# Edge decays of the chunked scan: products and exponentials per chunk, or rows stored once and spread by loads

## The edit

The cumulative sums for all 32 heads, both directions and the 4 latent chunks are now made once, ahead of the groups, as 64 rows of 512 tokens (8 products of 32 columns of rates with a mask), raised by one exponential and stored to a tensor in DRAM by four transfers. In each chunk ScalarE's queue issues two loads in place of the exponential; each reads four rows of 128 tokens and writes them to 64 partitions. The four products on bank 4, `widen` and the tile `avb` are gone. The semaphores follow: `finish` waits for the loads, and `exps` issues them only where the buffer of `ef` is free, at the places where the exponential stood.

```diff
--- before.py
+++ after.py
@@ -202,7 +202,8 @@
         mw_full, mw_free = [sem(f"mw_full{i}") for i in range(2)], sem("mw_free")
         in_crow, crow_ready, row_dg, row_ps, row_ev = map(
             sem, ("in_crow", "crow_ready", "row_dg", "row_ps", "row_ev"))
-        avb_ready = sem("avb_ready")
+        rows_ps, rows_ready, rows_out = map(sem, ("rows_ps", "rows_ready", "rows_out"))
+        ef_full = [sem(f"ef_full{i}") for i in range(2)]
         res_ready, in_poolw = sem("res_ready"), sem("in_poolw")
         rms_ready, h_ready, tr_ps, ht_ready = map(sem, ("rms_ready", "h_ready", "tr_ps", "ht_ready"))
         dt_ps, dt_abs, dt_exp, a_ready, seg_ps, seg_exp, dec_ready = map(
@@ -278,7 +279,6 @@
         m_mat = x_res[:, 2, :].rearrange("p (b h l) -> p b h l", b=2, h=HPG)
         sq = x_res[:, 3, :].rearrange("p (o t) -> p o t", o=2)
         row_diag = h_t[:, 0:2, 0:512].rearrange("p b (j m) -> p b j m", j=4)
-        avb = scr[:, 2560:3072].rearrange("p (w n) -> p w n", w=2)
         e_mat = scr[:, 3072:3584].rearrange("p (h l) -> p h l", h=HPG)
         t1 = scr[:, 3584:4096].rearrange("p (h l) -> p h l", h=HPG)
         xd = scr[:, 0:2560].rearrange("p (s w n) -> p s w n", s=5, w=2)
@@ -516,7 +516,7 @@
             def spread(g, c):
                 q = LAT * g + c
                 if q > 0:
-                    pool.wait_ge(dee_ps, 2 * q)
+                    pool.wait_ge(dee_ps, q)
                 for w, mask in ((0, mask_le), (1, mask_ge)):
                     g_.tensor_tensor(out=r1[:, w, :, :],
                                      in0=bc(av[:, CTX + c, g * HPG + w * HEADS:(g + 1) * HPG + w * HEADS], P),
@@ -668,29 +668,27 @@
                 if g < GROUPS:
                     act.dma_start(wbuf[:, 0, :], a["xbc_w"][g]).then_inc(w_full[0], 16)
 
-            def widen(g, c):
-                if LAT * g + c > 0:
-                    act.wait_ge(dee_ps, 2 * (LAT * g + c))
-                for w in range(2):
-                    s_.copy(avb[:, w, :].rearrange("p (h d) -> p h d", h=HPG),
-                            bc(av[:, CTX + c, g * HPG + w * HEADS:(g + 1) * HPG + w * HEADS], HD)).then_inc(
-                        avb_ready, n.post(avb_ready))
+            def decay_rows(g, c):
+
+                for half in range(2):
+                    src = a["decay_rows"][(2 * g + half) * HPG:(2 * g + half + 1) * HPG, c * P:(c + 1) * P]
+                    act.dma_start(ef[half * HD:(half + 1) * HD, c % 2, :].rearrange("p (r t) -> p r t", r=HPG),
+                                  src.unsqueeze(0).to_broadcast([HD, HPG, P])).then_inc(ef_full[c % 2], 16)
 
             def exps(g, c):
                 q = LAT * g + c
-                act.wait_ge(dee_ps, 2 * q + 1)
+                act.wait_ge(dee_ps, q + 1)
                 if q > 0:
                     act.wait_ge(m_ready, q)
                 s_.activation(e_mat, psum[:, 3, :].rearrange("p (h l) -> p h l", h=HPG), ACT.Exp).then_inc(
                     e_ready, n.post(e_ready))
-                act.wait_ge(dee_ps, 2 * q + 2)
-                if q + 1 < LAT * GROUPS:
-                    widen(*divmod(q + 1, LAT))
+                if q == 0:
+                    act.wait_ge(rows_out, 64)
                 if c == 0:
                     act.wait_ge(st_done, g + 1)
                 if c > 1:
                     act.wait_ge(y_ev, q - 1)
-                s_.activation(ef[:, c % 2, :], psum[:, 4, :], ACT.Exp).then_inc(e_ready, n.post(e_ready))
+                decay_rows(g, c)
 
             def normed(g):
 
@@ -724,6 +722,14 @@
                 if w == 0:
                     link(ins)
             ins.then_inc(seg_exp, n.post(seg_exp))
+            act.wait_ge(rows_ps, 1)
+            s_.activation(ef[0:2 * HEADS, 0, :], psum[0:2 * HEADS, 3, :], ACT.Exp).then_inc(
+                rows_ready, n.post(rows_ready))
+            act.wait_ge(rows_ready, 1)
+            by_pair = a["decay_rows"].rearrange("(g f w o) t -> f w g o t", f=2, w=2, o=2)
+            for w in range(2):
+                for half in range(2):
+                    act.dma_start(by_pair[half, w], ef[w * HEADS + half:(w + 1) * HEADS:2, 0, :]).then_inc(rows_out, 16)
             evacuate_conv(0, 2)
             silu(0, 0)
             silu(0, 1)
@@ -733,7 +739,6 @@
             evacuate_conv(0, 5)
             evacuate_conv(0, 6)
             load_xbc(1)
-            widen(0, 0)
 
             for g in range(GROUPS):
                 more = g < GROUPS - 1
@@ -1008,7 +1013,9 @@
             def tokens(g):
 
                 pe.wait_ge(xs_ready, CONVS * g + 3)
-                pe.wait_ge(e_ready, 2 * LAT * g)
+                pe.wait_ge(e_ready, LAT * g)
+                if g == 0:
+                    pe.wait_ge(rows_ready, 1)
                 for i, t in enumerate(TOKEN_ORDER):
                     if i == LAT:
                         pe.wait_ge(xs_ready, CONVS * g + 6)
@@ -1035,20 +1042,12 @@
             def decays(g, c):
                 q = LAT * g + c
                 pe.wait_ge(r_ready, 2 * (q + 1))
-                pe.wait_ge(e_ready, 2 * q)
+                pe.wait_ge(e_ready, q)
                 if c == 0:
                     pe.wait_ge(tok_ready, TT * (g + 1))
                 mm(psum[:, 3, :], mask_gt[:, :], r1[:, 0, :, :], start=True, stop=False)
                 mm(psum[:, 3, :], mask_lt[:, :], r1[:, 1, :, :], start=False, stop=True).then_inc(
                     dee_ps, n.post(dee_ps))
-                pe.wait_ge(avb_ready, 2 * (q + 1))
-                for w, mask in ((0, mask_le), (1, mask_ge)):
-                    for pair in range(2):
-                        o = (w * 2 + pair) * P
-                        ins = mm(psum[:, 4, o:o + P], avb[:, w, pair * P:(pair + 1) * P], mask[:, :],
-                                 start=True, stop=True)
-                ins.then_inc(dee_ps, n.post(dee_ps))
-
             def products(g, c):
 
                 if c == 0:
@@ -1094,6 +1093,11 @@
             mm(psum[:, 6, 0:n384 // 2], mask_gt[:, :], av[:, :, 0:HEADS], start=True, stop=True)
             mm(psum[:, 7, 0:n384 // 2], mask_lt[:, :], av[:, :, HEADS:2 * HEADS], start=True,
                stop=True).then_inc(seg_ps, n.post(seg_ps))
+            for c in range(LAT):
+                for w, mask in ((0, mask_le), (1, mask_ge)):
+                    ins = mm(psum[w * HEADS:(w + 1) * HEADS, 3, c * P:(c + 1) * P],
+                             av[:, CTX + c, w * HEADS:(w + 1) * HEADS], mask[:, :], start=True, stop=True)
+            ins.then_inc(rows_ps, n.post(rows_ps))
             for k in range(2, CONVS):
                 project(0, k)
 
@@ -1426,6 +1430,8 @@
             def recurrences(g):
                 where = {}
                 for s in range(5):
+                    if s == 0 and g == 0:
+                        dve.wait_ge(rows_out, 64)
                     if s == 0:
                         dve.wait_ge(st_ps, 2 * g + 1)
                     if s == 4:
@@ -1461,7 +1467,7 @@
                 q, b = LAT * g + c, c % 2
                 if c > 0:
                     triangles(g, c)
-                dve.wait_ge(e_ready, 2 * q + 1)
+                dve.wait_ge(e_ready, q + 1)
                 link(tt(m_mat[:, b, :, :], tw[:, :, :], e_mat, ALU.mult))
                 dve.wait_ge(cb_ps, q + 1)
                 tt(m_mat[:, b, :, :], m_mat[:, b, :, :], rep(psum[:, 2, 0:P], HPG),
@@ -1469,7 +1475,7 @@
 
             def finish(g, c):
                 q, b = LAT * g + c, c % 2
-                dve.wait_ge(e_ready, 2 * q + 2)
+                dve.wait_ge(ef_full[b], 32 * (2 * g + c // 2 + 1))
                 dve.wait_ge(y_ps, q + 1)
                 if c == 0:
                     dve.wait_ge(xs_ready, CONVS * (g + 1))
@@ -1969,6 +1975,8 @@
         given[f"in_{name}"] = array
         aps[name] = nc.dram_tensor(f"in_{name}", array.shape, _mybir.dt.from_np(array.dtype),
                                    kind="ExternalInput").ap()
+    aps["decay_rows"] = nc.dram_tensor("decay_rows", (2 * HEADS, SEQ), _mybir.dt.from_np(_np.dtype("float32")),
+                                       kind="Internal").ap()
     out = nc.dram_tensor("out_0", (SEQ, D), _mybir.dt.from_np(_np.dtype("float32")), kind="ExternalOutput").ap()
     hybrid(nc, aps, out)
     r = _run(nc, [given], core_ids=[0])
```

## The computation

```python
a = (dt * a_coef)                      # per token and head, one set per direction
a_cs = jnp.cumsum(a, axis=-1)          # within a chunk of 128
def ssd_scan(x, dt, a_coef, bm, cm, init):
    st_in, st_fin = ssd_states(xd, a_cs, bmc, init)
    lmat = jnp.exp(segsum(a))
    cb = jnp.einsum('bclgn,bcsgn->bcgls', cmc, bmc)
    y_diag = jnp.einsum('bcgls,bgrcls,bcsgrp->bclgrp', cb, lmat, xd)
    y_off = jnp.einsum('bclgn,bcgrpn,bgrcl->bclgrp', cmc, st_in, jnp.exp(a_cs))
    return (y_diag + y_off).reshape(x.shape), st_fin
# ssd_bidir runs it forward and on the reversed sequence and adds the two
```

## Where the time went without the edit

| what | value |
| --- | --- |
| median of 3 runs | 3404.43 us (3400.60 to 3409.11) |
| profiled execution | 3391.14 us; its span 3389.1 us, granted TensorE clock 0.972 |
| TensorE (PE) busy over the span | 3169.5 us, 94% |
| VectorE (DVE) busy | 2605.8 us, 77% |
| ScalarE (ACT) busy | 1080.2 us, 32% |
| GpSimd (POOL) busy | 1413.5 us, 42% |
| the groups of the scan | from about 116 to 750 us of the span |
| PE busy, 100 to 760 us | 616.78 of 660 us |
| DVE busy, the same stretch | 540.81 of 660 us |
| ACT busy, the same stretch | 244.24 of 660 us |

### Profiler output for the unedited kernel

How to read it: one execution, slowest core, us unless ns; L and a number is a source line. 1 busy time by engine, 2 the same in 40 slices (tenths; PEclk the granted TensorE clock), 3 DMA queues, 4 the chain that set the end, 5 groups by cost and what they waited for, 6 DMA issues and landing times. The chain is left out here.

```text
span 3389.1 us, 37230 instructions
## 1 busy us (share of the span) xinstructions
PE 3169.5 (94%) x12568; PEld 2116.6 (62%) x12568; DVE 2605.8 (77%) x4959; ACT 1080.2 (32%) x2526; POOL 1413.5 (42%) x1341
## 2 busy tenths in 40 slices
PE   7999999979999999999998898899999999899898
PEld 2555555544688878766664333688878766666343
DVE  2688888870698989997798663498989998699663
ACT  3243333330121149400484002121129701187000
POOL 1233333320123355546756650033355546755661
PEclk9999999989999999999999999999999999999999
DMA  5233232242558999999999994367999999999995
GB/s 222 75 102 104 100 106 100 100 143 75 187 192 321 338 376 363 365 366 409 408 378 388 409 396 170 137 228 267 329 354 376 348 359 409 409 380 377 408 401 221
DMA packets 246718, 948.76 MB, mean 280 GB/s; under 512 B 28288, under 2 KB 28416, under 8 KB 241280
## 3 DMA queue, kind: packets, MB, share of 16 engines
q0 software_dynamic: 147456, 536.94, 41.6%
q1 hardware_dynamic: 97056, 387.43, 30.5%
q10 hardware_dynamic: 2016, 22.02, 1.7%
HBM read 939.99 MB, written 6.29 MB: 279 GB/s over the span
## 5 line engine op out<-in xcount | busy, mean ns | idle before, releaser
L552 POOL DMA_INDIRECT mod_row<-in_u,ids x512 | 621.0, 1213 | 1141.9 <-DVE dots L1747 658.6
L1220 PE MATMUL psum<-v_blk,w_blk 128*128 128x512 f32 x2048 | 929.9, 605 | 50.1 <-DMA v_blk<-in_v 40.3
L925 PE MATMUL psum<-h_d,u_blk 128*128 128x256 f32 x4096 | 920.6, 383 | 24.7 <-DMA u_blk<-in_ut 23.8
L925 PEld LDWEIGHTS psum<-h_d,u_blk 128*128 128x128 f32 x4096 | 776.4, 191 | 168.6 <-DMA u_blk<-in_ut 35.8
L1322 DVE SCALAR_TENSOR_TENSOR y_acc<-v_ring,wts,y_acc 128x1024 f32<-128x1024 f32 x508 | 653.7, 1287 | 156.2 <-DMA v_ring<-in_v,ids 150.3
L1220 PEld LDWEIGHTS psum<-v_blk,w_blk 128*128 128x128 f32 x2048 | 385.6, 193 | 506.0 <-issue 411.1
L1747 DVE CUSTOM_DVE_ANT_0 mod_row<-mod_row,h_row 128x1024 f32<-128x1024 f32 x512 | 624.6, 1224 | 95.2 <-DMA mod_row<-in_u,ids 89.9
L560 POOL DMA_INDIRECT v_ring<-in_v,ids x512 | 582.3, 1137 | 246.4 <-issue 147.1
L925 PE MATMUL psum<-h_t,w_blk 128*128 128x512 f32 (+3 forms) x1184 | 442.2, 531 | 5.2 <-ACT h_t L636 5.2
L823 ACT ACTIVATE w_blk<-psum 128x512 f32<-128x512 f32 x128 | 76.0, 594 | 857.5 <-PE psum L925 857.5
L925 PEld LDWEIGHTS psum<-h_t,w_blk 128*128 128x128 f32 (+1 forms) x1184 | 223.7, 192 | 196.3 <-issue 185.2
(11 more groups left out here) (229 smaller groups left out, 2957.0 us busy)
## 6 DMA issues: line engine op xcount, KB each, us to landing
u_blk<-in_ut SPq DMA_DIRECT2D x256, 512.0 KB, 6.7
v_blk<-in_v SPq DMA_DIRECT2D x256, 512.0 KB, 6.8
w_blk<-in_mod_wt SPq DMA_DIRECT2D x80, 512.0 KB, 3.3
w_blk<-in_q_w SPq DMA_DIRECT2D x12, 2048.0 KB, 8.2
w_blk<-in_xbc_w ACTq DMA_DIRECT2D x7, 2048.0 KB, 9.2
w_blk<-in_mod_w SPq DMA_DIRECT2D x4, 2048.0 KB, 17.8
w_blk<-in_out_w SPq DMA_DIRECT2D x4, 2048.0 KB, 7.8
mod_row<-in_u,ids POOLq DMA_INDIRECT x512, 8.0
```

Source lines behind the costliest of these rows:

```text
L552: pool.indirect_dma_start(u_buf[k % RING], None, a["u"], bass.IndirectOffsetOnAxis(ids[:, i:i + 1], 0)).then_inc(u_full[k % RING], 16)
L925: ins = mm(dst, lhs(j), rhs(j), start=(j == 0), stop=(j == k - 1))
L1220: ins = mm(psum[:, 4 + 2 * t + h, :], w_blk[:, V_SLOTS[i], t * P:(t + 1) * P], v_blk[:, k % DRING, h * 512:(h + 1) * 512], start=(i == 0), ...
```

## Expected

TensorE was taken to bound the scan: 28.5 us saved over 32 chunks, less about 1.8 for new products, left some 26.7; less 4 for VectorE's limit and the last group, about 23. Forecast 3381 us, range 3374 to 3393.

## Measured

Run time went down by 0.74%.

| what | before | after |
| --- | --- | --- |
| median | 3400.60 us (5 runs, 3395.51 to 3409.11) | 3378.37 us (5 runs, 3371.55 to 3379.08) |
| ratio | | 0.9926, 95% interval 0.9905 to 0.9947 |
| profiled execution, span | 3391.14, 3389.1 us | 3379.08, 3377.3 us |

The kernel got faster by 0.7%: 22 us by the medians, 25 us by the means, from which the ratio is made.

The account below looks back on a forecast made before the run.

Parts of the forecast that it names:

- The main cause: Scan, every chunk: the edge-decay products lie on TensorE's path and cost 0.89 us per chunk, 28.5 us over 32 chunks.
- group of about 75 us: Scan: in a group of this length TensorE's only wait of size is 2.9 us, for the context channels' silu.
- ScalarE's relief: Every chunk: ScalarE loses two copies and one exponential; as the gain's source, a rival in the experiments, without a stated chance.
- The price ahead of the groups: Ahead of the groups: 8 new products, as many instructions as two chunks had, give back about 1.8 us.
- The loads: In the groups: `ef` is asked for 8 to 10 us after its buffer comes free, less only in the last group.
- ScalarE has room for the two issues: Every chunk: ScalarE, losing two copies and one exponential, can take on issuing the two loads.
- its 3.6 us: Last group: part of this saving is lost, as TensorE also waits there for ScalarE's diagonals and for VectorE.
- The second limit: Scan groups: VectorE, working almost without a break to the group's end, is 0.2 us short of being the limit.
- VectorE's wait for TensorE: Head of a group: VectorE waits 4.3 us for TensorE, of which about 2.7 us go.

## Review

### Why the prediction was right, and where a step of it missed

The forecast was 3381 us (3374 to 3393), 23 us under a kernel before at 3404.4. The kernel took 3378.4, 22 us under a kernel before that came out at 3400.6.

**The main cause stands.** TensorE bounds seven of the eight head groups, and the four edge-decay products cost it 0.89 us in each chunk. Without them groups 0 to 6 take 539.2 us instead of 564.0, a mean of 77.03 us per group (its period) instead of 80.58; the forecast's "group of about 75 us" was too short. With four products of that size put back and everything else of the change kept, the period was 80.6 us and the kernel took 3397.8 us. That four times 0.89 is just the 3.55 us between the means is in part luck: between groups of like clock it is 3.37 us, and the rest comes from the first group, whose clock at its head was 0.50 before and 1.00 after.

**The strongest rival, ScalarE's relief, is not the cause.** With ScalarE's two copies and one exponential put back, and the products still gone, the kernel took 3382.0 us and the period was 77.3 us, where 80.6 would have been the old one.

**The price ahead of the groups** was forecast at 1.8 us for the 8 new products, and the stage from the first products on the rates to the first group grew by 1.6 us. That stage also began 0.7 us later, which the forecast did not have; no run shows why.

**The loads** were forecast to be needed late, 8 to 10 us after their buffer comes free. It is later still: in the trace after, chunk 2's are issued at 402.01 and read at 422.27, and in the last group it is 12 to 14 us. No chunk's finish waits for one; they land 3.3 us after issue. Beside them the weight loads land after 4.4 us instead of 3.3 (3.3 to 4.6 in the five experiments with loads, 3.3 to 3.5 in the three without), and VectorE's waits for those stay at 0.2 us per load (14.2 us for 70 before, 16.0 for 75 after, 120 to 680 us). With the loads left out and GpSimd held off VectorE, the period was 77.0 us, as with them.

**"ScalarE has room for the two issues" failed in the last group.** The forecast let that group, which has no next group to project for, lose part of its 3.6 us. It lost all of it and 1.2 us more: 74.0 us up to the output projection, before 72.8. There ScalarE also makes diagonal matrices (`h_t<-ident,mod_col`) that TensorE multiplies in place of the projections, and TensorE waits for them. ScalarE's timeline after, then before:

```profile
690.24 1.25 ACTq L675 DMA_DIRECT2D ef<-decay_rows  x2
691.53 2.44 ACT L712 ACTIVATE h_t<-ident,mod_col 128x128 f32<-128x128 f32 x8 [5.56 <-issue]
```

```profile
712.69 0.60 ACT L693 ACTIVATE ef<-psum 128x512 f32<-128x512 f32 x1 [3.19 <-DVE mod_row L1319]
713.18 2.43 ACT L714 ACTIVATE h_t<-ident,mod_col 128x128 f32<-128x128 f32 x8
```

TensorE's timeline after, then before, and the view by windows after:

```profile
692.86 3.78 PE L1085 MATMUL psum<-h_t,ones 128*128 128x512 f32 x4 [7.53 <-ACT h_t L712]
```

```profile
714.50 3.54 PE L1086 MATMUL psum<-h_t,ones 128*128 128x512 f32 x4 [5.80 <-ACT h_t L714]
```

```profile
692.86:698.57 5.71, 5.71 (x9) 2.56 (x10) 1.40 (x2) 1.12 (x4) 0.63 (x1) 0.50 0.04 10
```

The diagonals start 1.29 us behind the issues. Before, they stood 0.49 us behind the exponential (712.69 to 713.18), so they are 0.8 us later. TensorE idles 7.53 us there, before 5.80, and the granted clock is 0.50 in the 5.7 us after it (before, for 3.4 us). So chunk 0's product on VectorE comes 39.15 us after the group's first transposes, before 37.87. From there VectorE works with a single wait of 1.1 us in both kernels and the output projection follows after 34.9 us in both, so TensorE's savings in this group buy nothing: the first fall into its wait for ScalarE, the others into its waits for VectorE. Without the loads, and with GpSimd held off VectorE, this group took 72.4 us. So of the 4.8 us between a gain of 3.6 and a loss of 1.2 the two issues make 1.6; the larger part is VectorE's chain, for which TensorE and ScalarE wait in that group.

**The second limit was placed right and its nature missed.** The forecast put VectorE 0.2 us short of being the limit and took off 4 us for that and the last group together. In the trace after, TensorE's outputs of chunk 1 start 0.15 us behind VectorE's finish. This limit took 0.2 us per group, 1.3 us in seven, and the last group lost 4.8 us. That the sum still came out within 1 us is luck: by the traces 6.1 us were lost at these two places where 4 were taken off, another 0.7 by the later start, and 1.2 us of luck with the clock at the groups' heads came back. At the head of a group VectorE's wait for TensorE fell from 4.3 to 2.5 us, where 2.7 of the 4.3 were to go. The edge is steeper than a second engine's chain. With one more product taken away, 0.86 us of TensorE per chunk, the kernel took 3390.7 us, 12 us more than after the change, and its scan ended 21.3 us later: GpSimd's spread of the rates, which TensorE's decay products release, fell on VectorE's last adds (2.42 us for 0.88), TensorE waited 2.83 us per group and in all groups but the first worked on at half clock. With that spread held for about 1 us the same kernel took 3367.6 us. The forecast's sum did not have this term; it came out since the change stops 0.2 us short of it.

The Trainium skill, on the page "SBUF — State Buffer", section "Who interferes with whom", says that a VectorE instruction with two SBUF inputs contends with a GpSimd instruction that reads SBUF, and that the order of issue decides who blocks. The trace agrees: both adds read two SBUF tiles, and the pair grew by 1.54 us when the first of two GpSimd operations of 1.04 and 1.22 us started 0.07 us ahead of it. With the spread held until behind the adds, it was the GpSimd operation that grew, to 1.89 us, beside a VectorE operation that had started 0.23 us ahead of it.

The Trainium skill, on the page "TensorE: Matmul & The Clock Gate", section "What's actually happening", says that activity releases TensorE's throttle and that it otherwise stands at 1.2 GHz. The rows here agree that idling can bring 1.2 GHz back, and show that the length of a wait alone does not decide it: the clock was 0.50 behind one of 7.53 us and 1.00 behind one of 1.29 us, but behind waits of 2.83 us it was 0.50 in later groups and 1.00 in the first, and behind the 2.91 us at the groups' heads it lay between 0.50 and 1.00.

**Open:** the stage behind the scan took 2645.3 us in the profiled execution of the kernel after, the longest of ten, and 2635 to 2643 in the experiments. So the medians of all eight lie 2 to 10 us lower against the kernel after than the ends of their scans say: 19.4 us for 28.7 with the products put back, 12 for 21.3 with one product less, and 7 to 11 us of gain without the loads, of which the scan shows 2.2 at most. No run shows the cause. Single executions of one kernel scatter by 7 to 15 us, and each kernel has one trace.

### What to carry to other kernels

Where one engine bounds a loop, price a removed product by the step between the starts of its neighbours in the timeline, times the rounds: 0.89 us x 28 gave 24.9 us, and 23.6 arrived between groups of like clock (24.8 with the clock's luck). Then look at each stage with another limit by itself (here the last group, where two DMA issues on ScalarE stood ahead of work that TensorE waited for). And ask what the shortened engine releases earlier: a GpSimd operation that moved by a microsecond onto two adds of VectorE turned a saving of 0.86 us per chunk into a loss of 12 us (21 us in the scan), and a wait of about 1 us on GpSimd gave 23 us back.

### What the runs showed of the hardware that was not expected

- Two adds of 128x256 float32 on VectorE took 2.42 us together in place of 0.88 when a GpSimd operation on SBUF had started 0.07 us ahead of them, and 0.88 when it started behind them. Then the GpSimd operation was the longer one, 1.89 us in place of 1.04.
- A wait of TensorE of 3.56 us cost 6.3 us, since the products behind it ran at half clock (2.07 us in place of 1.02 for one decay product); a wait of 1.29 us left the clock at 1.00. One and the same wait of 2.83 us, at the same place of the loop, left it at 1.00 in the first group and brought it to 0.50 in later ones, and only there was the time lost.
- Two loads that spread four rows of 512 bytes over 64 partitions each kept ScalarE's next operation back by 1.29 us, and in the last group that reached TensorE.
